# The first norm's scale rows on the weights' queue, and the first weight unit and norm in halves

**Trace summary.** The page is one execution under the profiler, slowest core; times in us unless marked ns, Lnnn a source line. Parts: engine busy times, 40 slices in busy tenths (PEclk is TensorE's granted clock), DMA queues, the critical chain, the costliest instruction groups (busy, mean ns, idle before and its releaser), DMA issues.

```text
span 1510.3 us, 22340 instructions
## 1 busy us (share of the span) xinstructions
PE 1479.1 (98%) x8690; PEld 1290.8 (85%) x8690; DVE 1109.8 (73%) x984; ACT 918.7 (61%) x860; POOL 71.3 (5%) x95
## 2 busy tenths in 40 slices
PE   6999999999999999999999999999999999999996
PEld 6889999899998889999788888888888888888885
DVE  5647466554446646566698888888888898898887
ACT  5655444434334655444577777777777777777774
POOL 4000000100001000000020000000000000000200
PEclk9999999999999999999999999999999999999998
DMA  8553443755526454441898998989999898998992
GB/s 328 189 174 140 164 159 130 314 210 194 173 77 251 169 169 166 141 168 56 351 379 341 395 398 348 420 341 397 382 362 419 345 395 368 375 418 344 380 421 91
DMA packets 60478, 417.02 MB, mean 276 GB/s; under 512 B 6961, under 2 KB 7089, under 8 KB 12161
## 3 DMA queue, kind: packets, MB, share of 16 engines
q1 hardware_dynamic: 54864, 397.43, 67.4%
q0 software_dynamic: 5552, 18.73, 3.2%
HBM read 405.09 MB, written 11.05 MB: 276 GB/s over the span
## 4 chain that ended last, share of the span: by engine, by line
PE 94%; DVE 3%; ACT 1%; issue 1%; DMA 1%; POOL 0%; POOLq 0%; DVEq 0%; ACTq 0%
PE ps L1564 30%; PE ps L1566 29%; PE ps L1565 29%; PE ps L1899 1%; PE ps L1670 1%; PE ps L1693 1%; DMA merged<-in_gain 1%; DVE w_lo L1032 0%; PE ps L1906 0%; PE ps L1679 0%; DMA raw<-in_moe_gu 0%; DVE w_lo L1329 0%; POOL rstd L508 0%; ACT w_hi L837 0%; PE ps L1915 0%
## 5 line engine op out<-in xcount | busy, mean ns | idle before, releaser
L1329 DVE TENSOR_TENSOR w_lo<-raw,w_hi 128x2048 fp32r<-128x2048 f32 x261 | 598.1, 2292 | 79.7 <-ACT w_hi L837 73.3
L837 ACT CAST w_hi<-raw 128x2048 fp32r<-128x2048 f32 x260 | 498.0, 1916 | 169.0 <-PE ps L1566 166.5
L1564 PE MATMUL ps<-act_hi,w_hi 128*128 128x256 f32 x1120 | 319.1, 285 | 1.8 <-DVE act_lo L1023 1.8
L1565 PE MATMUL ps<-act_lo,w_hi 128*128 128x256 f32 x1120 | 317.1, 283 | 0.0
L1566 PE MATMUL ps<-act_hi,w_lo 128*128 128x256 f32 x1120 | 317.0, 283 | 0.0
L1564 PE MATMUL ps<-w_hi,xs_hi 128*128 128x512 f32 x708 | 284.4, 402 | 0.6 <-DVE w_lo L1329 0.6
L1032 DVE TENSOR_TENSOR w_lo<-raw,w_hi 128x2048 fp32r<-128x2048 f32 x80 | 182.4, 2290 | 136.6 <-ACT w_hi L643 136.5
L1566 PE MATMUL ps<-w_hi,xs_lo 128*128 128x512 f32 x708 | 277.0, 391 | 0.0
L1565 PE MATMUL ps<-w_lo,xs_hi 128*128 128x512 f32 x708 | 276.2, 390 | 0.0
L643 ACT CAST w_hi<-raw 128x2048 fp32r<-128x2048 f32 x80 | 152.4, 1908 | 145.2 <-PE ps L1566 142.4
L1564 PEld LDWEIGHTS ps<-act_hi,w_hi 128*128 128x128 f32 x1120 | 214.8, 192 | 5.0 <-issue 3.7
(11 more groups left out here) (320 smaller groups left out, 1683.4 us busy)
## 6 DMA issues: line engine op xcount, KB each, us to landing
raw<-in_moe_gu SPq DMA_DIRECT2D x174, 1024.0 KB, 9.6
raw<-in_moe_w SPq DMA_DIRECT2D x88, 1024.0 KB, 9.5
raw<-in_mix_w SPq DMA_DIRECT2D x80, 1024.0 KB, 4.9
raw<-in_dense_gu SPq DMA_DIRECT2D x22, 1024.0 KB, 4.9
raw<-in_dense_w SPq DMA_DIRECT2D x11, 1024.0 KB, 4.9
x_rows<-zeros POOLq DMA_DIRECT2D x8, 512.0 KB, 6.3
xtok<-x_rows POOLq DMA_DIRECT2D x7, 512.0 KB, 8.2
y_rows<-yrow POOLq DMA_DIRECT2D x7, 512.0 KB, 9.0
```

The lines of the kernel that those rows point to most:

```text
L837: act.copy(w_hi[:, slot, :], src).then_inc(e_hi[t], 1)
L1329: dve.tensor_tensor(w_lo[:, slot, :], raw[:, 3 * t + fs, :] if src is None else src, f32(w_hi[:, slot, :]), ALU.subtract).then_inc(e_lo[t], 1)
L1564: pe.matmul(o, a_hi, b_hi, start=start, stop=False, skip_group_check=True)
L1565: pe.matmul(o, a_hi, b_lo, start=False, stop=False, skip_group_check=True)
```

**Timings so far.**

- time, median of 3 runs: 1512.11 us (1512.0 to 1512.8)
- profiled execution: time, span: 1511.81 us, 1510.3 us
- TensorE matmuls busy: 1479.1 us (98%)
- VectorE, ScalarE, GpSimd busy: 1109.8 us (73%), 918.7 us (61%), 71.3 us (5%)
- granted TensorE clock, mean: 0.997
- first weight matmul starts: 14.96 us

**Reference program.**

```python
def rms_norm(x, g):
    xf = x.astype(jnp.float32)
    y = xf * lax.rsqrt(jnp.mean(xf * xf, axis=-1, keepdims=True) + EPS)
    return (y * g.astype(jnp.float32)).astype(x.dtype)

def hybrid_mixer(h, w_in, ...):
    proj = h @ w_in                       # q, k, v, conv and GLA inputs
    ...

def reference(x, g_mix, w_in, ...):
    for l in range(DEPTH):
        h = rms_norm(x, g_mix[l])
        x = x + hybrid_mixer(h, w_in[l], ...)
        h = rms_norm(x, g_ffn[l])
        ...
    return rms_norm(x, g_final)
```

**Change tried.** The first norm's scale rows are sent on SyncE's queue, behind x and ahead of the weights, instead of on GpSimd's. Unit 0 is transferred, cast and subtracted in two halves of its columns (two of its four k slices each), the second half between the second and third activation block; TensorE waits for the first half before the unit and for the second before its third k slice. The first norm's multiplications go by halves of a row. Some semaphores are merged: the small weights' split on VectorE now waits for all four small loads rather than for its own.

```diff
@@ -371,6 +372,8 @@
         def _(sp):
             for t in range(TT):
                 sp.dma_start(xres[:, t, :], x[0, t * P:(t + 1) * P, :]).then_inc(x_loaded[t], 16)
+            sp.dma_start(gains, gain[0]).then_inc(gain0_loaded, 16)
+            sp.dma_start(raw[:, 0, 0:UN // 2], mix_w[0, 0, :, 0:UN // 2]).then_inc(u_raw, 16)
 
             def mixer_stream(l):
                 n = before_units(l)
@@ -380,7 +383,8 @@
                         sp.wait_ge(m_lo, n - MRING + 1)
                     elif l > 0:
                         sp.wait_ge(d_lo[slot % 3], NF)
-                    sp.dma_start(raw[:, slot, :], mix_w[l, u]).then_inc(m_raw[slot], 16)
+                    cols = slice(UN // 2 if n == 0 else 0, UN)
+                    sp.dma_start(raw[:, slot, cols], mix_w[l, u, :, cols]).then_inc(m_raw[slot], 16)
                     n += 1
 
             mixer_stream(0)
@@ -514,19 +518,18 @@
                 step[0] += 1
                 ins.then_inc(cstep, 1)
                 pool.wait_ge(cstep, step[0])
-            pool.dma_start(gains, gain[0]).then_inc(gain0_loaded, 16)
             link(pool.memset(ident[:, :], 0.0))
             link(pool.affine_select(out=ident[:, :], in_=ident[:, :], compare_op=ALU.not_equal, fill=1.0,
                                     base=0, pattern=[[-1, P]], channel_multiplier=1))
             pool.memset(mhalf[:, :], -0.5).then_inc(consts, 1)
             pool.wait_ge(consts, 1)
             inverse_root(0)
-            pool.dma_start(wsm[:, :, :, :], small_w[:, :, :, :]).then_inc(wsm_loaded, 16)
+            pool.dma_start(wsm[:, :, :, :], small_w[:, :, :, :]).then_inc(small_loaded, 16)
             pool.dma_start(bf[:, :], b_f[:, :]).then_inc(small_loaded, 16)
             pool.dma_start(prm[:, 0:NPRM], params[:, :]).then_inc(small_loaded, 16)
             pool.dma_start(wr[:, :, :], router_w[:, :, :]).then_inc(small_loaded, 16)
-            pool.memset(wsm_hi.bitcast(F32), 0.0).then_inc(s_zero, 1)
-            pool.memset(wsm_lo.bitcast(F32), 0.0).then_inc(s_zero, 1)
+            pool.memset(wsm_hi.bitcast(F32), 0.0).then_inc(zeroed, 1)
+            pool.memset(wsm_lo.bitcast(F32), 0.0).then_inc(zeroed, 1)
 
             link(pool.memset(tri[:, :], 1.0))
             link(pool.memset(tri[:, 0:P], 0.0))
@@ -629,6 +629,9 @@
 
             def act_hi_of(n):
                 for i, b in enumerate(blocks(n)):
+                    if n == 0 and i == 2:
+                        act.wait_ge(m_raw[0], 16)
+                        act.copy(w_hi[:, 0, UN // 2:UN], raw[:, 0, UN // 2:UN]).then_inc(m_hi, 1)
                     act.wait_ge(n_tr, 4 * n + i + 1)
                     act.copy(act_hi[:, 2 * b:2 * b + 2, :].rearrange("p a t -> p (a t)"), banks(4 + b)).then_inc(n_hi, 1)
 
@@ -763,7 +766,8 @@
                         act.copy(merged_hi[half], merged[:, 4 * half:4 * half + 4, :]).then_inc(mg_hi, 1)
 
             square_sums(0)
-            split_unit(0, 0)
+            act.wait_ge(u_raw, 16)
+            act.copy(w_hi[:, 0, 0:UN // 2], raw[:, 0, 0:UN // 2]).then_inc(u_hi, 1)
             act_hi_of(0)
             split_unit(0, 1)
             mixer(0)
@@ -983,7 +987,7 @@
 
             def normalise_half(n, t, half):
                 dve.wait_ge(n_rstd, TT * n + t + 1)
-                dve.wait_ge(gain_loaded, 16 * n)
+                dve.wait_ge(gain_loaded if n > 0 else gain0_loaded, 16 * max(n, 1))
                 cols = slice(half * UC, (half + 1) * UC)
                 dve.scalar_tensor_tensor(out=hn[:, t, cols], in0=xres[:, t, cols], scalar=rstd[:, t:t + 1],
                                          in1=gains[:, cols], op0=ALU.mult, op1=ALU.mult).then_inc(n_hn, 1)
@@ -1017,6 +1021,10 @@
 
             def act_lo_of(n):
                 for i, b in enumerate(blocks(n)):
+                    if n == 0 and i == 2:
+                        dve.wait_ge(m_hi, 1)
+                        dve.tensor_tensor(w_lo[:, 0, UN // 2:UN], raw[:, 0, UN // 2:UN], f32(w_hi[:, 0, UN // 2:UN]),
+                                          ALU.subtract).then_inc(m_lo, 1)
                     dve.wait_ge(n_hi, 4 * n + i + 1)
                     o = act_lo[:, 2 * b:2 * b + 2, :].rearrange("p a t -> p (a t)")
                     h = f32(act_hi[:, 2 * b:2 * b + 2, :]).rearrange("p a t -> p (a t)")
@@ -1044,8 +1052,8 @@
                     split[0] = count
 
 
-                dve.wait_ge(wsm_loaded, 16)
-                dve.wait_ge(s_zero, 2)
+                dve.wait_ge(small_loaded, 64)
+                dve.wait_ge(zeroed, 2)
                 cols = ((wsm[:, l, :, 0:HA], slice(0, HA)), (wsm[:, l, :, HA:SM], slice(DR, DR + LR)))
                 for w, c in cols:
                     ins = dve.tensor_copy(wsm_hi[:, :, c], w)
@@ -1060,7 +1068,6 @@
                 dve.tensor_copy(kh[0:DH, 1::2, :], banks(0 if G0 % 2 == 0 else 2, 2)[DH:P, :].rearrange(
                     "p (a t) -> p a t", t=S)).then_inc(s_odd, 1)
 
-                dve.wait_ge(small_loaded, 48)
                 dve.memset(ones8, 1.0).then_inc(dchain, 1)
                 chain[0] += 1
                 dve.wait_ge(s_done, l + 1)
@@ -1259,8 +1266,15 @@
                 dve.wait_ge(d_hi[t], s + 1)
                 dve.tensor_tensor(w_lo[:, t, :], raw[:, slot, :], f32(w_hi[:, t, :]), ALU.subtract).then_inc(d_lo[t], 1)
 
-            normalise_stream(0, n_hn)
-            split_unit(0)
+            for t in range(TT):
+                dve.wait_ge(n_sq, t + 1)
+                dve.tensor_scalar(sumsq[:, t:t + 1], sumsq[:, t:t + 1], EPS, None, ALU.add).then_inc(n_ms, 1)
+            for t in range(TT):
+                for half in range(2):
+                    normalise_half(0, t, half)
+            dve.wait_ge(u_hi, 1)
+            dve.tensor_tensor(w_lo[:, 0, 0:UN // 2], raw[:, 0, 0:UN // 2], f32(w_hi[:, 0, 0:UN // 2]),
+                              ALU.subtract).then_inc(u_lo, 1)
             act_lo_of(0)
             split_unit(1)
             dve.wait_ge(consts, 2)
@@ -1613,12 +1627,17 @@
                         if name == "out0":
                             pe.wait_ge(mg_out, 2 * l + j + 1)
                         hi, lo = operands[operand] if operand != "merged" else (merged_hi[j], merged_lo[j])
-                        pe.wait_ge(m_lo, u + 1)
+                        if u == 0:
+                            pe.wait_ge(u_lo, 1)
+                        else:
+                            pe.wait_ge(m_lo, u + 1)
                         steps = [(kk, c) for kk in range(KW) for c in range(4)] if ws else \
                             [(kk, c) for c in range(TT) for kk in range(KW)]
                         for kk, c in steps:
                             k = j * KW + kk
                             last = k == kt - 1
+                            if u == 0 and kk == KW // 2 and c == 0:
+                                pe.wait_ge(m_lo, 1)
                             ko = kk if operand == "merged" else k
                             if p == 0 and c == 0:
                                 stream_ready(2 * l, k)
```

More of the change, by code:

```diff
@@ L260, in hybrid_trunk @@
         small_loaded = sem("small_loaded")
-        wsm_loaded, wa2_loaded = sem("wsm_loaded"), sem("wa2_loaded")
+        wa2_loaded = sem("wa2_loaded")
         gain_loaded, out_stored = sem("gain_loaded"), sem("out_stored")
@@ L271, in hybrid_trunk @@
         evac_act, evac_dve = sem("evac_act"), sem("evac_dve")
-        s_zero, s_split, s_done, s_biased = sem("s_zero"), sem("s_split"), sem("s_done"), sem("s_biased")
-        s_aTc, s_ln, s_rows, s_fone = sem("s_aTc"), sem("s_ln"), sem("s_rows"), sem("s_fone")
+        zeroed, s_split, s_done, s_biased = sem("zeroed"), sem("s_split"), sem("s_done"), sem("s_biased")
+        s_aTc, s_ln, s_rows = sem("s_aTc"), sem("s_ln"), sem("s_rows")
         s_fout, s_frow, s_odd = sem("s_fout"), sem("s_frow"), sem("s_odd")
         gain0_loaded = sem("gain0_loaded")
+        u_raw, u_hi, u_lo = sem("u_raw"), sem("u_hi"), sem("u_lo")
         o_tile = sem("o_tile")
@@ L309, in hybrid_trunk @@
         e_pick, e_gath, e_xhi, e_x = sem("e_pick"), sem("e_gath"), sem("e_xhi"), sem("e_x")
-        rows_zero, zero_rows, r_place, e_sent = sem("rows_zero"), sem("zero_rows"), sem("r_place"), sem("e_sent")
+        zero_rows, r_place, e_sent = sem("zero_rows"), sem("r_place"), sem("e_sent")
         e_tok, e_y, y_stored, y_free, e_back = sem("e_tok"), sem("e_y"), sem("y_stored"), sem("y_free"), sem("e_back")
@@ L314, in hybrid_trunk @@
         l_yhi, l_ylo = sem("l_yhi"), sem("l_ylo")
-        r_zero, r_split, r_logit, r_lgT, r_iota = sem("r_zero"), sem("r_split"), sem("r_logit"), sem("r_lgT"), sem("r_iota")
+        r_split, r_logit, r_lgT, r_iota = sem("r_split"), sem("r_logit"), sem("r_lgT"), sem("r_iota")
         r_gates = sem("r_gates")
@@ L502, in inverse_root @@
                     pool.iota(iota_i, pattern=[[1, CAP]], base=0, channel_multiplier=0).then_inc(r_iota, 1)
-                    pool.memset(rw_hi.bitcast(F32), 0.0).then_inc(r_zero, 1)
```

(14 more changed lines are left out.)

**After the run.** Run time stayed within half a per cent, down by 0.13%.

| | before | after |
|---|---|---|
| median of 20 runs | 1512.02 us (1511.3 to 1512.8) | 1509.61 us (1508.76 to 1511.52) |
| ratio to before, 95% interval | | 0.9987 (0.9981 to 0.9993) |
| profiled execution: time, span | 1511.81 us, 1510.3 us | 1511.52 us, 1510.0 us |
| first weight matmul starts in it | 14.96 us | 12.89 us |

The kernel became 2.4 us faster by the medians (0.16%; 0.13% by the ratio in the table). The times of after fall into two groups: 13 runs at 1508.76 to 1509.92 us and 7 at 1510.86 to 1511.52. The profiled execution belongs to the upper group, so it shows what the change brought and what took it away again; no run of the lower group of this kernel was traced.

What follows compares the result with a forecast made beforehand. TensorE's fixed list of matmuls, busy 98% of the span, was the limit, with only its idle start touched. Gains of 2.2 (scale rows) and 1.1 (half split), less a little, made 3.2: 1512.1 to 1508.9 us, range 1507.9 to 1510.6.

Steps and rivals of the forecast that it cites:

- The scale rows land near 7.2 us, 2.2 us earlier: Kernel start: sent right behind x, the scale rows should land near 7.2 us, 2.2 us earlier than now.
- The four half normalisations: Kernel start, before the first unit's split: four half normalisations were to take 2.6 us and end at 9.8 us.
- The unit's first half lands near 8.5 us: Weight transfer at the start: the first half of the first unit should land near 8.5 us.
- the rate of 1 MB in 2.5 us: Transfers at the start: x's first half landed at 4.70 us, the first unit about 9.7, with 2 MB between them.
- 2.2 us from the scale rows and 1.1 from the half split: Chain to the first weight matmul: these two gains, less a little, were to give 3.2 us.
- The first unit's 48 matmuls come 0.12 us apart: TensorE's first weight matmuls: the chain spaces the first unit's 48 by 0.12 us, ending near 17.5 us.
- The second unit's split is just done, at 17.4: VectorE's queue: second unit's split done at 17.4 us as the first unit's matmuls end; half a microsecond's slip possible.
- The way to the slower side, small loads that hold up the narrow projection: Small weights' split waits for four small loads; landing at 30 us, they start the projection 9 us late, ending at 1518.
- its start of 11.75 us: TensorE's first weight matmul: forecast to start at about 11.75 us, against 14.96 before.

**Why the prediction was right in direction and too large in size.**

The forecast was 1508.9 us (1507.9 to 1510.6); 1509.61 was measured, a gain of 2.4 us instead of 3.2. The main cause of the gain is that the first weight matmul starts earlier, by 2.1 us in the trace (12.89 us instead of 14.96; 11.75 was forecast), and everything behind it is TensorE's fixed list. Two things keep it from 3.2: the first half of unit 0, the first unit of weights, lands late, and in a third of the runs TensorE does its first weight matmuls at the lower of its two clock levels, 0.213 us apart instead of 0.12.

- **"The scale rows land near 7.2 us, 2.2 us earlier": held within 0.3 us.** The first normalisation began at 7.50 us without a wait; VectorE had its second square sum to treat until 7.49. The four half normalisations ended at 10.24 us, 0.4 us later than forecast.
- **"The unit's first half lands near 8.5 us": this step failed.** It landed at 9.84, no earlier than the whole unit before (9.74), and VectorE waited 0.68 us for its cast. I had taken the rate of 1 MB in 2.5 us from whole, contiguous transfers. The half transfers read 4 KB pieces at a pitch of 8 KB and moved 250 to 303 GB/s. With the halves laid out contiguously the rate was 418 to 422 GB/s, the first half landed at 8.56 and the first weight matmul started at 12.14. With unit 0 in one transfer, still split in halves, it landed at 9.62, and the first weight matmul started at 12.67: the half transfers of the change brought little. In two other traces that have them the half landed at 9.52 and 9.18 us.
- **"2.2 us from the scale rows and 1.1 from the half split": the terms don't stand by themselves.** Two chains meet at the split of the first unit, the normalisation and the unit's own arrival and cast. With the scale rows alone moved, the kernel took 1513.08 us against 1511.92 before (ratio 1.0008, 0.9999 to 1.0017): the first weight matmul started at 15.10 us, because the whole unit's cast ended only at 12.0, and the earlier transposes left TensorE a pause of 2.26 us, behind which its clock fell. So the scale rows pay only where the unit's split comes earlier as well. What the half split gives without them was not run.
- **"The first unit's 48 matmuls come 0.12 us apart": failed in part of the runs.** In the profiled run of the change they came 0.213 us apart up to 17.7 us, which cost 2.2 us. Seven of 20 runs lie some 2 us above the others. With five transposes that nobody reads in the pause of 0.85 us ahead of the weights, none of 11 did (median 1509.36); with 34 of them ahead of the norm the median was 1508.99 and one of 11 came between the groups. So the gap between the groups is the clock's and not the supply's of weights. That the pause decides it rests on these counts; no trace shows the five transposes raising the clock. The Trainium skill's page "TensorE: Matmul & The Clock Gate" (section "What's actually happening") says that the number of slow matmuls at a start differs between runs of the same kernel; the two groups of times, 13 and 7 of 20, are in line with that.
- **"The second unit's split is just done, at 17.4": it ended at 18.29 us, and no wait of TensorE on it shows.** In the profiled run TensorE came to it only at 20.88 us itself.
- **The way to the slower side, small loads that hold up the narrow projection, did not occur.** VectorE went on to the small weights' split at 18.21 us without waiting for a transfer.

Where the first half lands on time, or TensorE is at its full clock, the medians come near the forecast, at 1509.13 and 1508.99 us, though no traced run reached its start of 11.75 us. That the median of the change lies inside the range owes something to luck: with unit 0 in one transfer six of 11 runs instead of seven of 20 lay in the slower group, and the median was 1511.02 us, outside it.

**What to carry to other kernels.**

Before crediting an earlier operand, write down every chain that meets at the first use: the one that ends second takes over, and moving only the first brought nothing here. An earlier start of preliminary work on TensorE may not be free if a pause follows it: look at the spacing of the first matmuls, and where it is near double, try to fill the pause with work that nobody reads. Before cutting a transfer in half, look at how its source lies: here the first half landed about 1 us earlier only when each half was contiguous.

**What the runs showed of the hardware.**

- Half rows of 4 KB at a pitch of 8 KB moved 250 and 303 GB/s in two windows of 1 us with the DMA engines 93 to 95% busy (250 and 279, 283 and 373 in two other traces); the same halves contiguous moved 418 to 422. Why the pitch costs this was not tried.
- TensorE at full clock, after a pause of 2.26 us, ran about 1 us of weight matmuls at 0.12 us and then, from 16.3 to 19.5 us, matmuls at 0.213 (granted clock 0.54 and 0.60 in those windows).
- Transposes alone raised the clock: behind 34 of them (5.51 us) most of the norm's sixteen took 273 ns each instead of 421, and the weight matmuls came 0.12 us apart from the second on, across a pause of 1.45 us.
- At the start of the execution after the change the profile's granted clock says 1.00 up to 17.7 us although the spacing, 0.213 us, is that of the lower level.
